# Two reorderings in a two-block transformer kernel: where a merge takes its low parts, and when the second norm vector is loaded

## What was changed

The low part of a merge's piece was taken right after that piece's own sum. Now, while the next job is still one of the merge's products, it is taken one job later, behind the next piece's product and sum; after the last product (job 7) the low parts of pieces 2 and 3 are both taken. In stages without such pieces nothing changes. In the first stage only the first norm vector is issued ahead of the setup's loads; the second one (the memory norm's) is issued behind the first four weight units and the small parameters.

```diff
-    def load_gains(self, sp):
+    def load_gains(self, sp, ahead=GAIN_SLOTS):
 
-        while self.gains_loaded < min(len(self.gains), self.gains_used + GAIN_SLOTS):
+        while self.gains_loaded < min(len(self.gains), self.gains_used + ahead):
...
+    merged_at = min((j for j, _i in split_waits), default=0)
...
         def _(sp):
+            if setup:
+                K.load_gains(sp, 1)
+                setup.loads(sp)
             K.load_gains(sp)
-            if setup:
-                setup.loads(sp)
...
                         nc.vector.tensor_tensor(dst, dst, arg, ALU.add).then_inc(e_vec.sem, e_vec.up())
-                operand(j + 1)
+                operand(j + (0 if j + 1 < merged_at else 1))
```

## What the kernel has to compute

```python
merged = sigmoid(gate_sb) * (o_sb @ w_sb_up) + sigmoid(gate_gdn) * (o_g @ w_gdn_up)   # block 1
x = x + merged @ w_mix_out
x = x + memory_cross_attention(rmsnorm(x, g_cross), rmsnorm(mem, g_mem), w_cq, w_ckv, w_co)
x = x + peer(rmsnorm(x, g_peer), ...)        # 8 heads, 16 experts each, rows gathered
...
merged = sigmoid(ga) * (y_a @ w_branch_a) + sigmoid(gb) * (y_b @ w_branch_b)           # block 2
h = h + merged @ w_out
```

## Where the time went without the edit

| | |
|---|---|
| median of 3 runs | 1981.58 us (1977.8 to 1986.32) |
| profiled execution | 1986.98 us, span 1985.3 us |
| busy: TensorE | 1625.2 us, 82% |
| busy: VectorE | 1263.5 us, 64% |
| busy: ScalarE | 607.6 us, 31% |
| busy: GpSimd | 1003.0 us, 51% |
| mean granted TensorE clock | 0.912 |

### Its profile

One profiled execution on the slowest core, in us unless ns is written; L12 is line 12 of the kernel. 1 busy time (PEld: TensorE's weight loads), 2 busy tenths in 40 slices (PEclk: granted clock), 3 DMA queues, 4 the chain that ended last, 5 costly groups with the idle time before them and its releaser, 6 DMA issues. The chain is left out here.

```text
span 1985.3 us, 22064 instructions
## 1 busy us (share of the span) xinstructions
PE 1625.2 (82%) x7643; PEld 1064.7 (54%) x7643; DVE 1263.5 (64%) x2788; ACT 607.6 (31%) x1151; POOL 1003.0 (51%) x1095
## 2 busy tenths in 40 slices
PE   7999999988898667776577899888898667776687
PEld 7998899874453223332233899874453223332233
DVE  6636375588676666676654536687766666666654
ACT  4464544432122122221221446422122122221121
POOL 3012000056777777777764000057777777777764
PEclk9999899998999888888889999998999888888789
DMA  7531355499999999999999563689999999999997
GB/s 240 177 100 45 127 194 191 159 338 368 410 409 409 409 410 409 409 409 410 409 409 365 182 191 107 212 308 388 409 409 409 409 409 409 409 410 410 410 409 282
DMA packets 243719, 644.22 MB, mean 325 GB/s; under 512 B 19541, under 2 KB 105354, under 8 KB 243610
## 3 DMA queue, kind: packets, MB, share of 16 engines
q0 software_dynamic: 147456, 536.94, 68.2%
q1 hardware_dynamic: 96154, 105.88, 16.7%
HBM read 641.69 MB, written 1.05 MB: 324 GB/s over the span
## 5 line engine op out<-in xcount | busy, mean ns | idle before, releaser
L1994 DVE SCALAR_TENSOR_TENSOR ex_uj<-wring,ps 128x1024 f32<-128x1024 f32 x496 | 605.3, 1221 | 406.0 <-DMA wring<-in_peer_u,ex_idx 402.1
L2254 PE MATMUL ps<-ex_v,ex_diag 128*128 128x512 f32 x1336 | 626.7, 627 | 201.6 <-ACT ex_diag L2114 195.5
L2139 POOL DMA_INDIRECT wring<-in_peer_u,ex_idx x496 | 466.9, 941 | 187.6 <-issue 90.9
L2254 PEld LDWEIGHTS ps<-ex_v,ex_diag 128*128 128x128 f32 x1336 | 266.0, 202 | 549.3 <-issue 324.5
L2254 PE MATMUL ps<-value_rows,ex_diag 128*128 128x512 f32 x664 | 310.6, 623 | 101.1 <-ACT ex_diag L2114 96.0
L2151 POOL DMA_INDIRECT ex_v<-in_peer_v,ex_idx x340 | 320.6, 943 | 114.0 <-issue 88.4
L2254 PEld LDWEIGHTS ps<-value_rows,ex_diag 128*128 128x128 f32 x664 | 131.7, 201 | 273.6 <-issue 165.8
L2139 POOL DMA_INDIRECT ex_v<-in_peer_u,ex_idx x16 | 16.4, 1022 | 474.2 <-PE ps L279 469.9
L204 DVE TENSOR_TENSOR w_lo<-wring,w_hi 128x1024 fp32r<-128x1024 f32 (+1 forms) x160 | 187.5, 1212 | 105.0 <-ACT w_hi L195 104.0
L2114 ACT ACTIVATE ex_diag<-ident,ex_weight 128x128 f32<-128x128 f32 x500 | 159.9, 390 | 191.6 <-PE ps L2254 109.0
L2099 ACT ACTIVATE ex_active<-ex_hidden 128x16 f32<-128x16 f32 x32 | 6.9, 215 | 641.9 <-DVE ex_uj L1994 641.9
(11 more groups left out here) (455 smaller groups left out, 2449.2 us busy)
## 6 DMA issues: line engine op xcount, KB each, us to landing
wring<-in_w_in SPq DMA_DIRECT2D x42, 1024.0 KB, 5.6
wring<-in_w_ckv SPq DMA_DIRECT2D x8, 1024.0 KB, 5.2
wring<-in_peer_u,ex_idx POOLq DMA_INDIRECT x496, 15.2
ex_v<-in_peer_v,ex_idx POOLq DMA_INDIRECT x340, 13.9
wring<-in_w_mix_out SPq DMA_DIRECT2D x4, 1024.0 KB, 7.2
wring<-in_w_cq SPq DMA_DIRECT2D x4, 1024.0 KB, 5.2
wring<-in_w_co SPq DMA_DIRECT2D x4, 1024.0 KB, 5.3
value_rows<-in_w_pq SPq DMA_DIRECT2D x4, 1024.0 KB, 10.6
```

The costliest lines, as they stand in the source:

```text
L1994: ve.scalar_tensor_tensor(out=uj[i % 2], in0=u_row(i), scalar=1.0, in1=tokens(g // PH), op0=ALU.mult, op1=ALU.mult, accum_out=hidden[:, g ...
L2139: nc.gpsimd.indirect_dma_start(u_row(i), None, table_u, bass.IndirectOffsetOnAxis(ap=idx[:, g // PH, i % PER_T:i % PER_T + 1], axis=0)).th ...
L2254: last = mm(ps[:, 2 * T + c, :], diag[:, n % DIAGS, :], value_slot(v_slot(j))[:, c * BANK:(c + 1) * BANK], start=j % PER_T == 0, stop=ends)
```

## Forecast, written ahead of the run

No single engine was taken to bound the kernel near the change: VectorE alternates with ScalarE, TensorE waits for low parts. Merges 2.1 us plus start 1.0 us made 3.1 us: 1981.6 becomes 1978.5 us, range 1973.5 to 1983.5.

## Measured

The kernel needs nearly the same time, 0.2% less.

The changed kernel took 1981.06 us in the median of 14 runs (1973.94 to 1984.15), the kernel before 1984.45 us in 14 runs of the same comparison (1977.8 to 1987.44; the three runs known before the change had a median of 1981.58 us). The ratio is 0.998, with a 95% interval of 0.997 to 0.9989: 0.2% faster, about 4 us, clear of noise and smaller than the spread of single runs. The profiled execution took 1983.02 us with a span of 1981.3 us.

A forecast was written before the change was run, and what follows sets the result against it.

The forecast's parts named there:

- within 0.5%: Whole kernel: time stays within 0.5% (9.9 us) of before, chance 0.92; faster by more 0.05, slower by more 0.03.
- the first merge: First merge of the kernel: replaying it with the new order was claimed to save about 1.0 us.
- the start: Start of the first stage: moving the memory vector brings the first product forward, estimated 1.0 us, between 0 and 1.6.
- the second merge: Second merge: with the new order the last low part was to end about 1.1 us earlier.
- replay: Second merge: VectorE's reordered work replayed with the rows' 0.68, 0.69 and 0.70 us; last low part about 1.1 us earlier.
- wait earlier rather than much less: TensorE in the merges: pieces 1 and 2 come later than before, so its waits move earlier rather than shrink much.
- the four gaps of 0.70 us: Each merge: VectorE's idle gaps while ScalarE rounds the high part go, but not all of the saving reaches the end.
- The slow side: Each merge: TensorE, also held for piece 1, has clock-dropping gaps, some 3 us each, giving about 1985 us.

## Looking back

### Why the prediction was right in size, and where its terms were off

The prediction said 1978.5 us with a range of 1973.5 to 1983.5, 3.1 us less than before, and "within 0.5%" at 0.92. Measured: 1981.06 us against 1984.45 us, ratio 0.998 (0.997 to 0.9989), about 4 us less. The traces account for 0.88 us in the first merge, 1.97 us in the second and about 0.2 us at the start, together 3.1 us, which the interval (2 to 6 us) contains. That this sum equals the predicted one is luck: the start was put 0.8 us too high and the second merge 0.9 us too low, and the two misses cancel. The range of 10 us was also wide beside a change of 3 to 4 us, and it was set around the median of three runs, which lay 2.9 us below that of the 14.

**The main cause is the order of the low parts in the merges.** With the new order alone and the vectors loaded as before, the kernel took 1982.24 us against 1984.38 us (ratio 0.9984, 0.9971 to 0.9996) and both merges shrank as with the full change: the second, from VectorE's fifth product in the merge to its last output sum, from 25.61 to 23.70 us. With the norm vectors' load order changed alone that stretch was 25.75 us and the ratio 1.0008 (0.9995 to 1.0022).

**The first merge was put at 1.0 us; it gave 0.88.** VectorE's own work there finished 1.49 us earlier (the memory norm started 15.48 instead of 16.97 us after the fifth product), but TensorE ends the stretch, and its waits for low parts fell only by 0.8 us, from 1.4 to 0.6 us.

**The second merge was put at 1.1 us; it gave 1.97, and this is the term that was sized too small.** Its replay went as far as the last low part, and that far it held: the end moved by 1.17 us, from 13.57 to 12.40 us after the fifth product. TensorE's second job with the output weights needs the split weights whose low part VectorE takes behind that of the piece; it began 15.20 us after the fifth product before and 14.08 us after the change, 1.12 less, so the replay held there too. What it left out is the stretch from there to TensorE's last product, which went from 10.09 to 9.24 us, 0.85 less. In both profiles some 15 of the 96 products in a row take 0.41 us instead of 0.28, with a granted clock down to 0.52 before and 0.56 after in stretches of 2 us (0.5 is the lower of the clock's two levels, 1.2 GHz). Before, 15 of them lay behind the start of that second output job; after, 6, since the slow stretch began earlier, inside the first output job. There it cost little: part of it lay where TensorE would have waited for the weights. TensorE's idle time between its first and last product with the output weights fell from 3.80 us (1.52, 1.68 and 0.60) to 2.02 us (0.97 and 1.05), and the third wait, 0.60 us for the split weights, is gone. The prediction expected TensorE to wait earlier rather than much less; it waited earlier and less. The timeline of TensorE shows where it went; before:

```profile
1270.94 0.39 PE L565 MATMUL ps<-w_hi,XNT_high 128*128 128x256 f32 x1 [1.68 <-DVE XNT_low L627]
1271.16 0.28 PE L565 MATMUL ps<-w_hi,XNT_low 128*128 128x256 f32 x1
...
1272.51 0.55 PE L565 MATMUL ps<-w_hi,XNT_high 128*128 128x256 f32 x1 [0.60 <-DVE w_lo L204]
1272.86 0.41 PE L565 MATMUL ps<-w_hi,XNT_low 128*128 128x256 f32 x1
```

and after:

```profile
1267.91 0.36 PE L567 MATMUL ps<-w_hi,XNT_high 128*128 128x256 f32 x1 [1.05 <-DVE XNT_low L629]
1268.11 0.28 PE L567 MATMUL ps<-w_hi,XNT_low 128*128 128x256 f32 x1
...
1268.95 0.41 PE L567 MATMUL ps<-w_hi,XNT_high 128*128 128x256 f32 x1
...
1270.02 0.41 PE L567 MATMUL ps<-w_lo,XNT_high 128*128 128x256 f32 x1
1270.23 0.50 PE L567 MATMUL ps<-w_hi,XNT_high 128*128 128x256 f32 x1
```

The other kernels bear out the split. The three that defer the third piece's low part (the full change, the new order alone, the third piece alone) have 6 or 7 slow products behind the start of the second output job and take 9.24 to 9.36 us from there to the last product; the three that don't have 15 or 16 and take 10.08 to 10.23 us. The vanished wait alone gives nothing: with the load order changed alone the slow stretch also began inside the first output job and there was no wait for the weights, but it lasted for 21 products, the second job began 15.20 us after the fifth product as before, and no time was gained. Its rows:

```profile
1265.89 0.58 PE L567 MATMUL ps<-w_hi,XNT_high 128*128 128x256 f32 x1 [1.68 <-DVE XNT_low L629]
...
1267.46 0.55 PE L567 MATMUL ps<-w_hi,XNT_high 128*128 128x256 f32 x1
```

So 1.1 us of the 1.97 follow from the order of VectorE's work, and 0.85 us from where the slow stretch fell. It went with the order in all six profiles, one for each kernel; what decides when the clock falls was not tested.

**Of the four gaps of 0.70 us, two counted in the second merge.** The prediction said that not all of them reach the end. Deferring only the third piece's low part, with the first two gaps left in place, let TensorE begin its second output job 1.39 us earlier than before, which is two gaps, and brought the second merge to 23.45 us, as good as the full change; deferring only the first two pieces gained 0.38 us at that job and left the merge at 25.21 us. VectorE reaches the last low part through the third piece's gap and the last one. The first two lie ahead of a wait for rounded weights (1.05 us in the changed kernel, 0.26 before), which takes up most of what they free. In the first merge the two parts were not so far apart: 0.79 us with the third piece deferred alone, 0.71 us with the first two, 0.88 us with all three. The Trainium skill, PSUM — Partial Sum Buffer, section Engine vs sequencer instructions, calls ScalarE's and VectorE's queues strict FIFO: first in, first out. The trace agrees: before the change VectorE idled for 0.69 us ahead of the third low part, until 1267.47 us, although the next product it had to use was long done, as TensorE had begun with the output weights at 1265.19 us (the rows of VectorE and of TensorE):

```profile
1267.47 0.69 DVE L627 TENSOR_TENSOR XNT_low<-gates,XNT_high 128x512 fp32r<-128x512 f32 x1 [0.69 <-ACT XNT_high L578]
```

```profile
1265.19 0.28 PE L565 MATMUL ps<-w_hi,XNT_high 128*128 128x256 f32 x1
```

**The start was put at 1.0 us; it gave about 0.2, and this step failed.** The estimate supposed that the second norm vector (the memory norm's), issued behind the first (the mixing norm's), shared its transfer and slowed it, and that moving it would bring the first product 1.0 us forward. The wait for the mixing vector ended at 8.90 and 8.71 us with the memory vector moved and at 9.33, 8.87, 9.32 and 8.98 us without, 0.3 us apart in the mean and overlapping. The first product started at 16.83 us in the mean with it moved, 17.06 us without. The small parameters did land 1.0 to 1.8 us earlier (14.30 and 13.72 us against 15.27 to 15.53), but the first product waited for the split weights, which VectorE takes behind the normalised rows: it started 7.75 to 8.05 us after the normalisation began in all six profiles. The Trainium skill, DMA: Bandwidth & Descriptors, section Two DMAs through the same engine are not ordered, says that within one queue of one DMA engine descriptors start in order but are pipelined. By that rule the vector ahead starts first whatever stands behind it, and with some 0.3 us between the means of the two orders the traces agree.

**The slow side did not come about.** The prediction's way to a slower kernel had TensorE held for the second piece as well and a clock that falls for it, some 3 us lost in each merge. TensorE was held for the second piece, 0.97 us in the second merge and 0.25 us in the first, but the waits as a whole fell, the first merge stayed at a granted clock of 1.00, and the second had as many slow products as before.

### What to carry to other kernels

When an engine finishes an item, hands it to another engine and then waits for it to come back, put the next item's work in between, but count only the gaps ahead of the last item: in the second merge here one deferred piece of four did the work of three. Replay the order of the work through to the consumer's last instruction, not to the last producer's, and keep apart what the consumer's clock does on the way: here it made 0.85 us of a stretch's 1.97. And measure a gain of a few microseconds as a stretch between two fixed instructions of the same profile, since the position of that stretch differed by 5 us between executions. Even a forecast whose total fits is to be checked term by term, as two misses can cancel.

### What the runs showed of the hardware that was not expected

TensorE ran slow at the start of the first stage in some executions and not in others, and the recorded clock did not always show it. In the changed kernel the products took 0.41 us each from 17.25 us on, where the same product takes 0.28 us later, while the granted clock is recorded as 1.00. In the kernel with the new order alone, whose program up to there is that of the kernel before, the second product still took 0.28 us and those of 0.41 us began at 17.50 us, and there the clock is recorded as 0.50 from 17.5 to 20 us. With the load order changed alone no product at the start was slow. From the first product to the hundredth it took 14.54 us before, 14.40 us after, and 13.44, 11.95, 13.44 and 12.82 us in the four experiments: this spread of 2.6 us is far more than the 0.2 us by which the first product moved, and it follows neither of the two edits. The expert stages and the end also moved on their own: from the second merge's last output sum to the end of the span it is 702.4 us before, 701.5 us after, and 702.0, 701.9, 700.6 and 700.7 us in the four experiments, a spread almost as large as the gain of the second merge. So the 4 us of the whole can't be assigned to the stages to better than that.
